# First attention of a two-block transformer: the value product as three products of rounded halves

**Profile.** The page is one execution under the profiler, slowest core; times in us unless marked ns, Lnnn a source line. Parts: engine busy times, 40 slices in busy tenths (PEclk is TensorE's granted clock), DMA queues, the critical chain, the costliest instruction groups (busy, mean ns, idle before and its releaser), DMA issues.

```text
span 2458.2 us, 32039 instructions
## 1 busy us (share of the span) xinstructions
PE 2443.1 (99%) x11945; PEld 2033.0 (83%) x11945; DVE 1494.9 (61%) x1999; ACT 988.6 (40%) x1352; POOL 1236.1 (50%) x879
## 2 busy tenths in 40 slices
PE   9999999999999999999999999999999999999998
PEld 8778888888888888888888888888888888888887
DVE  6657777786685777784334566666224133466667
ACT  4445444444565444444324333333332223433332
POOL 4224555644333555554423566665444443566664
PEclk9999999999999999999999999999999999999999
DMA  5212333332222233333221322333222322233222
GB/s 182 67 52 91 103 102 102 103 120 87 69 69 86 86 103 102 102 103 103 69 69 58 125 96 98 102 103 116 98 85 70 103 69 85 95 103 100 96 97 83
DMA packets 173703, 230.93 MB, mean 94 GB/s; under 512 B 11670, under 2 KB 128540, under 8 KB 173468
## 3 DMA queue, kind: packets, MB, share of 16 engines
q1 hardware_dynamic: 173596, 229.44, 28.6%
HBM read 227.32 MB, written 2.10 MB: 93 GB/s over the span
## 4 chain that ended last, share of the span: by engine, by line
PE 65%; issue 21%; POOL 12%; DVE 2%; DMA 0%; ACT 0%; POOLq 0%; SPq 0%; DVEq 0%; ACTq 0%
POOL w_lo L749 12%; PE banks L838 11%; PE banks L839 11%; PE banks L840 11%; PE banks L1634 6%; PE banks L1635 6%; PE banks L1636 6%; PE banks L849 1%; PE banks L850 1%; PE banks L851 1%; PE banks L1121 1%; PE banks L1142 1%; PE banks L1090 1%; PE banks L1077 1%; PE banks L1096 1%
## 5 line engine op out<-in xcount | busy, mean ns | idle before, releaser
L749 POOL TENSOR_TENSOR w_lo<-w_raw,w_hi 128x512 fp32r<-128x512 f32 (+1 forms) x820 | 1167.3, 1455 | 1202.8 <-ACT w_hi L1919 1192.8
L1919 ACT ACTIVATE w_hi<-w_raw 128x2048 fp32r<-128x2048 f32 x204 | 390.4, 1914 | 457.4 <-PE banks L840 176.5
L838 PE MATMUL banks<-h_hi,w_hi 128*128 128x512 f32 x1448 | 567.3, 392 | 0.3 <-POOL w_lo L749 0.3
L840 PE MATMUL banks<-h_hi,w_lo 128*128 128x512 f32 x1448 | 563.5, 389 | 0.0
L839 PE MATMUL banks<-h_lo,w_hi 128*128 128x512 f32 x1448 | 563.4, 389 | 0.0
L838 PEld LDWEIGHTS banks<-h_hi,w_hi 128*128 128x128 f32 x1448 | 271.8, 188 | 62.0 <-issue 4.2
L839 PEld LDWEIGHTS banks<-h_lo,w_hi 128*128 128x128 f32 x1448 | 271.9, 188 | 56.8 <-issue 1.2
L840 PEld LDWEIGHTS banks<-h_hi,w_lo 128*128 128x128 f32 x1448 | 271.8, 188 | 56.9
L2526 DVE TENSOR_TENSOR x_residual<-x_residual,banks 128x512 f32<-128x512 f32 x103 | 69.9, 685 | 132.0 <-PE banks L851 85.7
L3024 DVE TENSOR_TENSOR work<-banks,work 128x512 f32<-128x512 f32 x44 | 30.4, 691 | 191.7 <-PE banks L840 191.7
L1634 PE MATMUL banks<-w_hi,act_hi 128*128 128x512 f32 x352 | 136.9, 389 | 0.0
(11 more groups left out here) (330 smaller groups left out, 4678.9 us busy)
## 6 DMA issues: line engine op xcount, KB each, us to landing
w_raw<-in_ffn_w_in SPq DMA_DIRECT2D x44, 1024.0 KB, 5.1
w_raw<-in_ffn_w_up SPq DMA_DIRECT2D x32, 1024.0 KB, 5.3
w_raw<-in_ffn_w_down SPq DMA_DIRECT2D x52, 512.0 KB, 4.5
w_raw<-in_ret_w_in SPq DMA_DIRECT2D x24, 1024.0 KB, 5.1
w_raw<-in_ffn_w_out SPq DMA_DIRECT2D x36, 512.0 KB, 4.4
w_raw<-in_diff_w_qkv SPq DMA_DIRECT2D x12, 1024.0 KB, 5.1
w_raw<-in_fox_w_in SPq DMA_DIRECT2D x12, 1024.0 KB, 5.3
w_raw<-in_ret_w_out SPq DMA_DIRECT2D x8, 1024.0 KB, 5.0
```

The costliest lines, as they stand in the source:

```text
L749: nc.gpsimd.tensor_tensor(m.w_lo[:, sl, at], m.w_raw[:, sl, at], m.w_hi[:, sl, at].bitcast(F32), ALU.subtract)\
L838: mm(out, hi, x[0][:, k, :], start=k == 0, stop=False)
L840: last = mm(out, lo, x[0][:, k, :], start=False, stop=k == kc - 1)
L1919: m.nc.scalar.activation(m.w_hi[:, sl, 0:width], m.w_raw[:, sl, 0:width], ACT.Copy).then_inc(m.sem("w_hi_ready"), 1)
```

**Starting point.**

- time, median of 3 runs: 2461.55 us (2461.15 to 2461.76)
- profiled execution, its own time: 2460.22 us
- span of its trace: 2458.2 us
- TensorE (PE) busy: 2443.1 us, 99%
- VectorE (DVE) busy: 1494.9 us, 61%
- ScalarE (ACT) busy: 988.6 us, 40%
- GpSimd (POOL) busy: 1236.1 us, 50%

**Reference program.**

```python
def _mla(x, positions, w_dq, q_norm, w_uq, w_dkv, kv_norm, w_ukv, w_o):
    ...
    q = jnp.concatenate([q[..., :MLA_NOPE], _rope(q[..., MLA_NOPE:], positions, MLA_ROPE_THETA)], axis=-1)
    ckv = x @ w_dkv
    c_kv = _rmsnorm(ckv[..., :MLA_KV_LORA], kv_norm)
    k_pe = _rope(ckv[..., None, MLA_KV_LORA:], positions, MLA_ROPE_THETA)
    kv = (c_kv @ w_ukv).reshape(b, s, h, MLA_NOPE + MLA_V)
    k = jnp.concatenate([kv[..., :MLA_NOPE], jnp.broadcast_to(k_pe, (b, s, h, MLA_ROPE))], axis=-1)
    v = kv[..., MLA_NOPE:]
    ...
        p = _causal_probs(q_blk, k, start, scale)
        return jnp.einsum('bhqk,bkhd->bqhd', p.astype(v.dtype), v)
    ...
    return o.reshape(b, s, h * MLA_V) @ w_o
```

**Patch.** The transposed probabilities and the values of the first attention are kept as hi and lo, in fp32r, in the space of the input features' buffers (h_hi, h_lo). ScalarE's copies write the hi parts; VectorE subtracts them from the PSUM banks and writes the lo parts (`turned_low`, `values_low`). The value product is then 12 products per head instead of 4, first the eight with the probabilities' hi part, then the four with their lo part. Waits that guarded the PSUM banks by ScalarE's copies are now waits for VectorE's subtractions (`mla_turned_lo`, `mla_v_lo`).

```diff
--- before.py
+++ after.py
@@ -435,6 +435,9 @@
     m.q, m.k, m.v = view(0, 1024, 2), view(1024, 1024, 2), view(2048, 1024, TT)
     m.q_pe, m.q_pe_swap, m.k_pe = view(3072, 512), view(5376, 512), view(3584, 512)
     m.probs, m.probs2, m.turned = view(4096, 1280), view(5376, 1280), view(6656, 1280)
+    flat_hi, flat_lo = (h[:, :, :].rearrange("p k t -> p (k t)") for h in (m.h_hi, m.h_lo))
+    m.mla_v = tuple(h[:, 0:1024].rearrange("p (t n) -> p t n", t=TT) for h in (flat_hi, flat_lo))
+    m.mla_turned = tuple(h[:, 1024:2304] for h in (flat_hi, flat_lo))
     m.tmp = view(3072, 1024, 2)
     m.rot_tmp = [tok[:, 512 * n:512 * n + 512] for n in range(2)]
     m.k_pe_tmp = [m.turned[:, 512 * n:512 * n + 512] for n in range(2)]
@@ -1090,6 +1093,17 @@
                 last = mm(out[:, q * P:(q + 1) * P], m.turned[:, at:at + P], m.v[:, kb, j * P:(j + 1) * P], start=kb == 0, stop=kb == q)
         last.then_inc(s("diff_values"), 1)
         return
+    if t == "mla":
+        values, turned = m.mla_v, m.mla_turned
+        for low in range(2):
+            for n, kb in enumerate((0, 1, 3, 2)):
+                pe.wait_ge(*m.upto("mla_turned_lo" if low else "mla_turned_in", 3 * head + (1, 2, 2, 3)[n]))
+                w, x = T - kb * P, turned[low][:, TURNED[kb]:TURNED[kb] + T - kb * P]
+                for part in range(2 - low):
+                    last = mm(out[:, kb * P:T], values[part][:, kb, j * P:(j + 1) * P], x,
+                              start=n == 0 and not low and not part, stop=n == 3 and low == 1, skip_group_check=True)
+        last.then_inc(s("mla_values"), 1)
+        return
     for n, kb in enumerate((0, 1, 3, 2)):
         pe.wait_ge(*m.upto(f"{t}_turned_in", 3 * head + (1, 2, 2, 3)[n]))
         w = T - kb * P
@@ -1109,7 +1123,7 @@
         pe.wait_ge(*m.upto("fox_c_high", 1))
         pe.wait_ge(*m.upto("fox_sel", 1))
     if head:
-        pe.wait_ge(*m.upto(f"{t}_turned_in", 3 * head))
+        pe.wait_ge(*m.upto("mla_turned_lo" if t == "mla" else f"{t}_turned_in", 3 * head))
     if t == "diff":
         places = {(q, n): (bank, at) for q, n, bank, at, _ in score_tiles("diff")}
         for q, n in DIFF_ISSUE:
@@ -1155,7 +1169,7 @@
         return
     for q in (0, 2, 3, 1) if head == 0 else range(TT):
         if head == 0:
-            pe.wait_ge(*(m.upto("lat_rows", 2), m.upto("mla_pe_steps", 5), m.upto("mla_v_in", 2), m.upto("mla_v_in", 4))[q])
+            pe.wait_ge(*(m.upto("lat_rows", 2), m.upto("mla_pe_steps", 5), m.upto("mla_v_lo", 2), m.upto("mla_v_lo", 4))[q])
         plain(q, True)
     pe.wait_ge(*m.upto("k_pe_in", 2))
     pe.wait_ge(*m.upto("mla_pe_in", p + 1))
@@ -1190,7 +1204,7 @@
     q_lat, kv_lat = (m.act_hi[:, 2:5, :], m.act_lo[:, 2:5, :]), (m.act_hi[:, 0:2, :], m.act_lo[:, 0:2, :])
 
     def wait(event, n):
-        pe.wait_ge(*m.upto(f"{t}_{event}", n))
+        pe.wait_ge(*m.upto("mla_v_lo" if (t, event) == ("mla", "v_in") else f"{t}_{event}", n))
 
     def output_added(p, bank):
 
@@ -2032,7 +2046,8 @@
     def turned(head):
         for n, w in enumerate((512, 512, 256)):
             act.wait_ge(*m.upto(f"{t}_turned", 3 * head + n + 1))
-            run(m.turned[:, 512 * n:512 * n + w], b[n][:, 0:w], ACT.Copy).then_inc(s(f"{t}_turned_in"), 1)
+            out = m.mla_turned[0] if t == "mla" else m.turned
+            run(out[:, 512 * n:512 * n + w], b[n][:, 0:w], ACT.Copy).then_inc(s(f"{t}_turned_in"), 1)
 
     def head_out(head):
         act.wait_ge(*m.upto(f"{t}_values", head + 1))
@@ -2063,7 +2078,8 @@
             act.wait_ge(*m.upto("blocks_done", BLOCK[names[0], f"v{part}" if t == "mla" else part]))
             src = b[value_bank(t, p, half)][:, 256 * (tile % 2):256 * (tile % 2) + 256]
             scale = m.rcol[:, tile:tile + 1] if t == "mla" else 1.0
-            run(m.v[:, tile, :], src, ACT.Copy, scale=scale).then_inc(s(f"{t}_v_in"), 1)
+            out = m.mla_v[0] if t == "mla" else m.v
+            run(out[:, tile, :], src, ACT.Copy, scale=scale).then_inc(s(f"{t}_v_in"), 1)
 
     def split(name):
         act_split(m, act, [name])
@@ -2746,6 +2762,19 @@
         else:
             v.tensor_tensor(m.act_lo[:, at, :], out[:, :], m.act_hi[:, at, :].bitcast(F32), ALU.subtract).then_inc(s(f"{t}_o_lo"), 1)
 
+    def turned_low(head):
+        for n, w in enumerate((512, 512, 256)):
+            dve.wait_ge(*m.upto("mla_turned_in", 3 * head + n + 1))
+            hi, lo = (x[:, 512 * n:512 * n + w] for x in m.mla_turned)
+            v.tensor_tensor(lo, b[n][:, 0:w], hi.bitcast(F32), ALU.subtract).then_inc(s("mla_turned_lo"), 1)
+
+    def values_low(p, half):
+        for tile in (2 * half, 2 * half + 1):
+            dve.wait_ge(*m.upto("mla_v_in", TT * p + 2 * half + 2))
+            src = b[value_bank(t, p, half)][:, 256 * (tile % 2):256 * (tile % 2) + 256]
+            v.scalar_tensor_tensor(out=m.mla_v[1][:, tile, :], in0=src, scalar=m.rcol[:, tile:tile + 1], in1=m.mla_v[0][:, tile, :].bitcast(F32),
+                                   op0=ALU.mult, op1=ALU.subtract).then_inc(s("mla_v_lo"), 1)
+
     def added(p, n, sums=False):
         banks = output_banks(t, p)
         dve_add_block(m, dve, t, n, b[banks[n % len(banks)]], [f"{t}.o{p}"], n, None, [p], p == 0, sums)
@@ -2756,6 +2785,7 @@
             take("k", 0, 0), rows_of_queries(), take("k", 0, 1), rope_of_queries()
             dve.wait_ge(*m.upto("masks_in", 16))
             take("q", 0, 0), rotate(0), join_rotated(0), take("q", 0, 1)
+            values_low(0, 0), values_low(0, 1)
         elif t == "fox":
             dve_fox_gates(m, dve, take)
         else:
@@ -2773,12 +2803,12 @@
         if t == "mla":
             if p > 1:
                 take("k", p, 0)
-            maxima(c)
+            turned_low(a), maxima(c)
             if p == 1:
                 take("k", p, 1), normalize(c), head_low(a), take("q", p, 1), rotate(p), join_rotated(p)
             else:
                 head_low(a), take("q", p, 1), normalize(c), take("k", p, 1), rotate(p), join_rotated(p)
-            head_low(c)
+            turned_low(c), head_low(c), values_low(p, 0), values_low(p, 1)
         elif t == "fox":
             head_low(a), maxima(c), take("q", p, 1), take("k", p, 0), normalize(c), take("k", p, 1), head_low(c)
         else:
@@ -2798,12 +2828,12 @@
     def last_rotary_pair():
         p = PAIRS - 1
         a, c = 2 * p, 2 * p + 1
-        take("q", p, 0), take("k", p, 0)
-        maxima(a - 1), take("q", p, 1), normalize(a - 1), head_low(a - 2), rotate(p), join_rotated(p), head_low(a - 1)
-        maxima(a), normalize(a), take("k", p, 1)
-        drained(0, 0), drained(0, 1), drained(0, 2), head_low(a)
+        take("q", p, 0), take("k", p, 0), turned_low(a - 2)
+        maxima(a - 1), take("q", p, 1), normalize(a - 1), head_low(a - 2), rotate(p), join_rotated(p), turned_low(a - 1), head_low(a - 1)
+        values_low(p, 0), maxima(a), values_low(p, 1), normalize(a), take("k", p, 1)
+        drained(0, 0), drained(0, 1), turned_low(a), drained(0, 2), head_low(a)
         maxima(c), normalize(c, [0, 1, 2]), drained(0, 3), normalize(c, [3])
-        drained(0, 4), drained(0, 5), head_low(c)
+        turned_low(c), drained(0, 4), drained(0, 5), head_low(c)
         end(by_tile(ROW_ADDS, lambda n: drained(1, n)), drain_complete(t))
 
     def last_pair():
```

**Outcome.** Change in run time: +0.64%.

The kernel became slower: 2476.35 us (median of 4, 2475.39 to 2478.07) against 2461.35 us (median of 4, 2460.11 to 2461.76) on the same chip, ratio 1.0064 with an interval of 1.0052 to 1.0076. The span of the trace grew from 2458.2 to 2473.3 us. The direction was forecast; the size was not: +9 us forecast, +15.0 us by the medians, near the upper end of the range given (2464 to 2477 us).

What follows compares the result with a forecast made beforehand. TensorE was taken to bound the stage: waits of about 10.7 us, less 1 us of saving in heads 0, 6 and 7, net +9.7 us, less a little for unseen slack, gave 2470.5 us, range 2464 to 2477.

Steps and rivals of the forecast that it cites:

- the sum of the waits: TensorE's waits for low halves over all heads and the output block: about 10.7 us.
- the last pair of heads: Heads 6 and 7: low values stand between maxima and normalization, behind ScalarE's exponentials; 2 us lost.
- The saving: Value product: about 0.3 us less per head, 2.5 us over eight; counts only in heads 0, 6 and 7, 1 us.
- The waits in heads 0 to 5: Head 0's scores end about 2 us later; value products of heads 1 to 5 lose 2.2, 0.5, 1.5, 0.5, 1 us.
- The output block after pair 0: Output block behind the first pair of heads: it waits for low values, 1 us.
- the rotation: VectorE's low parts stand behind it: head 1's value product ends 2.2 us late, head 3's likewise 1.5 us.

**Why the direction was right and the size too small.**

The forecast was 2470.5 us, +9 us: TensorE bounds the stage, the new product saves a little, and TensorE waits for low halves that VectorE, working in order, makes too late. The kernel took 2476.35 us, +15.0 us. The mechanism held. The step that failed is the sum of the waits: it put the last pair of heads at 2 us, where 3.8 us were measured, and it put at nothing the fall of TensorE's clock after a wait (1.7 us) and the add of an output block that the low halves delay before the last head (1.6 us).

**The main cause.** TensorE waits for VectorE's low halves, and for VectorE's other work that they push back. With the twelve products of the change but no low halves made or waited for, the kernel took 2458.04 us, 18.3 us less than with them (the kernel before took 2460.25 us when measured beside the one and 2461.35 us beside the other); in the traces 17.66 us of that had arisen by the value product of the last head, inside the changed stage. When VectorE did as many subtractions at the same places and TensorE did not wait, the delay by then was 6.13 us. So about two thirds, 11.5 us, are there only with TensorE's waits for the low halves and what these set off, and one third comes from the longer list of VectorE, all of it from head 6's normalization on.

**The saving: right.** Forecast about 0.3 us per head, from 1.75 us by the price of wide products and somewhat more for the narrow ones; a value product that does not wait takes 1.90 us instead of 2.16. Heads 0, 6 and 7 show the 0.25 us; in the others the wait swallows it.

**The waits in heads 0 to 5: right, a little small.** The forecast had head 0's scores wait for the values' low halves, 2 us, and the value products of heads 1 to 5 for the probabilities', 2.2, 0.5, 1.5, 0.5 and 1 us. From event to event the lag behind the kernel before grew by 2.4 us in head 0 and by 2.4, 0.5, 1.7, 0.5 and 1.2 us in the others: 8.7 us against 7.7.

**The fall of the clock: not in the sum.** Waiting was priced as the length of the wait alone. After the wait in head 1, when TensorE had been busy for 0.49 of 2 us, the granted clock fell to 0.50, its lower level of 1.2 GHz, and the next scores took 3.85 us instead of 2.16: 1.7 us more. The Trainium skill, "TensorE: Matmul & The Clock Gate", section "What's actually happening", says that the throttled state is the default and that activity lifts it; the rows agree in that the fall follows a pause and ends while TensorE works again. Two other kernels with the same wait show the fall at the same place, with scores of 3.28 and 3.19 us.

**The output block after pair 0: its wait did not show.** The forecast gave 1 us, as this block waits for the low halves of the next pair's values. The scores ahead of it, slowed by the clock, covered it; in a kernel that makes only the values' low halves, where the clock stayed up at that point, TensorE waited 1.2 us, against 0.2 us in the kernel before. So the fall took the place of this wait, and only about 0.7 us of its 1.7 come on top of what was forecast.

**The last pair: mis-sized, 3.8 us instead of 2.** The order was read rightly: VectorE makes low halves of the values between head 6's maxima and its normalization, behind ScalarE's exponentials, and TensorE waits for the normalization. But the forecast kept the normalization's old pace. Pushed back, it ran into GpSimd's split of the next weights, and its 384- and 512-wide steps took 1.50 and 1.29 us instead of 0.42 and 0.49: 1.9 us. With those low halves put behind the normalization, the steps took 0.42 and 0.48 us again, turning head 6 started 2.2 us earlier, and the kernel took 2474.46 us, a gain that the intervals alone do not establish. The Trainium skill, "SBUF — State Buffer", section "Who interferes with whom", names `tensor_scalar` among the operations of VectorE that can take the port pair shared with GpSimd, where the loser waits for the whole instruction of the other. The trace agrees: the first slow step starts at 177.08 and GpSimd at 177.09 us, and the step ends 1.50 us later, about one GpSimd instruction (mean 1.455 us). In the kernel where TensorE did not wait for the low halves the two start together again (165.54 us), and the step takes 1.48 us.

**The late add before head 7: not in the sum, 1.6 us.** The low halves of head 7 were put ahead of two adds of output blocks to the residual. The next output block needs the bank that the first add frees, so TensorE waited 1.6 us. The wait is there whenever VectorE makes the probabilities' low halves, read or not, and absent without them.

**The balance.** The lag grew by 8.7 us in heads 0 to 5, 1.7 us with the clock, 3.8 us at head 6 and 1.9 us before head 7 (the late add among them), 16.1 us; less the 0.25 us that head 0 saves and 0.2 us that TensorE waited before pair 0's output block in the kernel before, that is about 15.6 us. The trace has a lag of 15.67 us where head 7's value product starts (196.75 against 181.08 us), and of 15.1 us in the span.

**What was not settled.** The low halves of the odd heads' probabilities stand behind the rotation, which the forecast named as the reason for the waits in heads 1, 3 and 5. Put ahead of it, those waits vanished, but the kernel took 2477.36 us, no less: the rotation came later, and with it the swap of the queries, the copies of the values and their low halves. TensorE's clock fell twice in its profiled execution: head 0's scores took 3.81 us instead of 2.34, and the first output-block products behind pair 0 0.43 us each instead of 0.23. An estimate from these rows is 1.5 and 2.9 us, 2.7 us more than the one fall in the change cost, and that kernel starts head 7's value product 2.5 us after the change (199.21 against 196.75 us). Without the falls the two would be about level, so the move would still have gained nothing: the 1.6 us that a head's three subtractions take delay something at either place. Why the clock fell twice there and once in the change stays open.

**What to carry to other kernels.**

When the bounding engine is saturated, a cheaper operation on it is worth only what its new inputs leave of it: here 0.26 us per head were bought with 2.5 us per head of subtraction (20.3 us over eight heads) on an engine that works in order and whose results TensorE needs at every head. Read from the timeline what the helper is doing at the moment when its product is wanted, put the new work there, and then follow what that pushes back, including the next resource that the pushed-back work meets. Price a pause of TensorE by its length and, as a chance, by the slower stretch that may follow it.

**What the runs showed of the hardware.**

- The length of the wait alone does not tell whether the clock falls. The wait of 1.9 us in head 1 was followed by a fall in all three traces that have it. A wait of 2.2 us before turning head 6 was followed by full clock in the trace of the change (1.00 from 180 to 182 us, turning 1.31 us), and by 0.50 in the kernel with the values' low halves alone (turning 2.40 us); one of 3.1 us, in the kernel where TensorE does not wait for the low halves, by full clock (1.00 from 168 to 172 us). Each of these traces is one execution.
- A fall can cost as much as the wait before it: 1.7 us in the scores (3.85 us instead of 2.16) after the wait of 1.9 us in head 1, and 1.3 us in the turning (2.40 us instead of 1.09) after the one of 2.2 us. The longest in the traces lasted from 96 to 102 us, with output-block products at 0.43 us instead of 0.23, about 2.9 us by estimate, after waits of 1.0 and 1.8 us.
- Products of rounded halves in pieces of 128 to 512 columns take 1.90 us for 3 times 1280 columns, 0.49 ns per column, and f32 products 2.16 us for 1280 columns, 1.69 ns per column: 3.4 times the price. The narrow pieces cost little: by the 0.23 us of a 512-wide product the three would take about 1.75 us, 0.15 us less.
